# mLSTM core: keys, values and gate rows turned by VectorE in 32 by 32 blocks, decode memories updated by ScalarE and VectorE

## The edit

- VectorE turns the 12 key and value tiles with `nc.vector.transpose`, which transposes each 32 by 32 block of its operand. A 128 x 512 tile takes 16 such instructions, each of 32 partitions x 128 elements, and each writes its block to the partitions where it belongs. Seven tiles are turned behind the kv chunks 5 to 11, three behind the qo chunks 0 to 2, and the last two in halves behind the qo chunks 5, 6, 8 and 9.
- The gate rows become columns in the same way, four instructions a set, in the kv stage. The decode rates travel to all partitions through a DRAM tensor.
- The decode samples' values are turned once by VectorE, stored to DRAM as rows and loaded back on 4 groups of 8 partitions. For each sample `nc.vector.stream_shuffle` spreads its row over all partitions (128 x 1024 elements), ScalarE multiplies the row by the weighed key in four instructions of 128 x 256, and VectorE adds the result to the old memory.
- TensorE loses the transposes, the gate columns and the outer products. The query of a memory moves into the next qo chunk, behind its seventh of eight steps; the normaliser's small product and what VectorE does with it move from the stage behind into the qo stage.

```diff
@@ -245,11 +243,11 @@
         ml.top = prob_end
-        vmask = ml("vmask", [STACK, 2, NH, DV], F32R)
+        vbc = ml("vbc", [P, 2, NH * DV])
+        stok = at("stok", [STOK, DV], ml.top)
+        vrows = ml("vrows", [P, NH * DV])
+        vturn = ml("vturn", [P, 2 * NH, 32])
         qmask = ml("qmask", [P, 2, NH, DEC])
-        stok = at("stok", [STOK, DV], ml.top)
-        kst = ml("kst", [STACK, NH, P], F32R)
-        vst3 = ml("vst3", [STACK, NH, DV], F32R)
         cring = ml("cring", [P, 2, NH, DV])
@@ -644,6 +641,20 @@
                 pool.dma_start(mspread[n], g.m_rows[n:n + 1, :].to_broadcast([P, SEQ])).then_inc(s_mspread, 16)
+            pool.wait_ge(s_rexp, 1)
+            pool.dma_start(g.s_rows, srow[:].rearrange("n a b -> n (a b)")).then_inc(s_rst, 16)
+            pool.wait_ge(s_rst, 16)
+            pool.dma_start(sbc[:].rearrange("p n a b -> p (n a b)"),
+                           g.s_rows.rearrange("n k -> (n k)").unsqueeze(0).to_broadcast([P, NH * 3 * DEC])
+                           ).then_inc(s_rates, 16)
+            pool.wait_ge(s_zero, 1)
+            pool.wait_ge(s_vturn, 1)
+            for a in range(4):
+                pool.dma_start(g.v_rows.rearrange("b (i a f) -> b i a f", a=4, f=32)[:, :, a, :],
+                               vturn[32 * a + 32 - DEC:32 * a + 32]).then_inc(s_vst, 16)
+            pool.wait_ge(s_vst, 16 * 4)
+            for a in range(4):
+                pool.dma_start(vrows[32 * a:32 * a + DEC, :], g.v_rows).then_inc(s_vrow, 16)
             pool.wait_ge(s_mm, CHUNK0["qo"])
@@ -831,9 +843,22 @@
                     high(*ahead("kv", c + 2))
-            act.wait_ge(s_rows, 1)
-            nc.scalar.activation(erow, brow[:], ACT.Exp, scale=-1.0).then_inc(s_rexp, 1)
-            nc.scalar.activation(srow[:], srow[:], ACT.Exp).then_inc(s_rexp, 1)
+                if c == 4:
+                    act.wait_ge(s_rows, 1)
+                    nc.scalar.activation(srow[:], srow[:], ACT.Exp).then_inc(s_rexp, 1)
+                    nc.scalar.activation(erow, brow[:], ACT.Exp, scale=-1.0).then_inc(s_rexp, 1)
+                if c == 8:
+                    act.wait_ge(s_dml, 1)
+                    nc.scalar.activation(wcol[:], wcol[:], ACT.Exp).then_inc(s_wcol, 1)
+            def outer_product(b):
+                if b == 0:
+                    act.wait_ge(s_kw1, 1)
+                act.wait_ge(s_vbc, b + 1)
+                for n in range(NH):
+                    row = vbc[:, b % 2, n * DV:(n + 1) * DV]
+                    last = nc.scalar.activation(row, row, ACT.Copy, scale=ntmp[:, 0, n, b:b + 1])
+                last.then_inc(s_outer, 1)
+
             def decays(n):
@@ -869,14 +889,9 @@
             for c in range(COUNT["qo"]):
-                if c < NH:
-                    for i in range(3 * c, 3 * c + 3):
-                        if i % 2:
-                            turn_read(i)
                 high(*ahead("qo", c + 2))
-                if c == 4:
-                    act.wait_ge(s_dml, 1)
-                    nc.scalar.activation(wcol[:], wcol[:], ACT.Exp).then_inc(s_wcol, 1)
+                if 3 <= c < 3 + DEC:
+                    outer_product(c - 3)
                 if c in (5, 8):
@@ -1319,33 +1334,6 @@
-            def turn_tile(i):
-
-                if i >= 2:
...
             def memory_query(b):
@@ -1355,36 +1343,23 @@
-            def sample_products(b):
-                if b == 0:
-                    pe.wait_ge(s_tra, 3 * NH // 2)
...
+            def sample_norms():
+
+                pe.wait_ge(s_prod, 1)
+                nc.tensor.matmul(side[:, 0, 0:NH * DEC], ones, ntmp[:, 1].rearrange("p n b -> p (n b)"),
+                                 start=True, stop=True).then_inc(s_qns, 1)
...
                     pe.wait_ge(s_root, 1)
-                if c < NH:
-                    def turning(k):
-                        if c == 0 and k == 1:
...
+                def querying(k):
+                    if c >= NH and k == QUERIED:
+                        memory_query(c - NH)
+                    if c == 6 and k == QUERIED:
+                        sample_norms()
+
+                chunk("qo", c, X, between=querying)
@@ -1433,7 +1409,6 @@
             values(0, 0, 2)
-            memory_query(DEC - 1)
             scores(2)
@@ -1997,6 +1970,36 @@
                 nc.vector.tensor_scalar(srow[:, 2, :], mout[:, 1:], -1.0, None, ALU.mult).then_inc(s_rows, 1)
+
+            def turn_tile(i, a0=0, a1=4):
+
+                for a in range(a0, a1):
+                    blocks = kvq[32 * a:32 * a + 32, i, 0:SEQ].rearrange("p (j b t) -> p j b t", b=4, t=32)
+                    for b in range(4):
+                        rows = slice(32 * b, 32 * b + 32)
+                        if i < NH:
+                            dst = ktok[rows, :, i, 32 * a:32 * a + 32]
+                        else:
+                            n, half = divmod(i - NH, 2)
+                            dst = vtok[rows, :, n, half * P + 32 * a:half * P + 32 * a + 32]
+                        last = nc.vector.transpose(dst, blocks[:, :, b, :])
+                if a1 == 4:
+                    last.then_inc(s_turned, 1)
+
+            def rows_to_columns(out, rows):
+
+                blocks = rows.rearrange("p (j b t) -> p j b t", b=4, t=32)
+                for b in range(4):
+                    last = nc.vector.transpose(out[32 * b:32 * b + 32], blocks[:, :, b, :])
+                last.then_inc(s_cols, 1)
+
+            def column_shifts():
+                dve.wait_ge(s_cols, 2)
+                dve.wait_ge(s_mspread, 16 * NH)
+                for n in range(NH):
+                    nc.vector.tensor_tensor(wcol[:, 0:NB, n], acol[:, :, n], ends(n), ALU.subtract)
+                    last = nc.vector.tensor_tensor(wcol[:, NB:, n], ends(n)[:, 0:NB - 1], ends(n)[:, 1:NB], ALU.subtract)
+                last.then_inc(s_dml, 1)
@@ -2011,70 +2014,57 @@
                     shift_rows()
-            def gate_columns():
-                dve.wait_ge(s_cols, 1)
-                chain.did(nc.vector.tensor_copy(acol[:].rearrange("p b n -> p (b n)"), sums[:, 1, 0:16]))
...
+                    rows_to_columns(acol_wide, cv[0:32, 0:SEQ])
+                if c == 6:
+                    dve.wait_ge(s_rexp, 2)
+                    rows_to_columns(ecol_wide, u[0:32, 1, 0:SEQ])
+                if c > 4:
+                    turn_tile(c - 5)
+                if c == 7:
+                    column_shifts()
+            nc.vector.transpose(vturn[:], kvq[:, NH:3 * NH, T - 32:T]).then_inc(s_vturn, 1)
             def new_memory(b):
-                if b + 1 < DEC:
-                    mask(b + 1)
-                dve.wait_ge(s_outer, b + 1)
                 if b >= 2:
...
                                         ALU.mult)
+                dve.wait_ge(s_outer, b + 1)
                 dve.wait_ge(s_cin[b % 2], 16 * (b // 2 + 1))
...
                         out=cring[:, b % 2, n, :], in0=cring[:, b % 2, n, :], scalar=sbc[:, n, 0, b:b + 1],
-                        in1=side[:, n // 2, (n % 2) * DV:(n % 2 + 1) * DV], op0=ALU.mult, op1=ALU.add)
+                        in1=vbc[:, b % 2, n * DV:(n + 1) * DV], op0=ALU.mult, op1=ALU.add)
                 last.then_inc(s_cnew, 1)
+
+            def spread_values(b):
+                if b == 0:
+                    dve.wait_ge(s_vrow, 16 * 4)
+                if b >= 2:
+                    dve.wait_ge(s_cnew, b - 1)
+                nc.vector.stream_shuffle(vbc[:, b % 2, :], vrows[:], [b] * 32).then_inc(s_vbc, 1)
+
+            wold, wnew = sbc[:, :, 0, :], sbc[:, :, 1, :]
+
+            def sample_keys():
+                dve.wait_ge(s_rates, 16)
+                nc.vector.tensor_tensor(ntmp[:, 0], kvq[:, 0:NH, SEQ:T], wnew, ALU.mult).then_inc(s_kw1, 1)
+                dve.wait_ge(s_kw1, 1)
+                chain.link(nc.vector.tensor_tensor(nst[:], nst[:], wold, ALU.mult))
+                chain.link(nc.vector.tensor_tensor(nst[:], nst[:], ntmp[:, 0], ALU.add))
+
+            def norm_inverses():
+                dve.wait_ge(s_qns, 1)
+                flat_rs = rs[:].rearrange("p n b -> p (n b)")
+                nc.vector.tensor_scalar(flat_rs, side[:, 0, 0:NH * DEC], 1.0, None, ALU.mult).then_inc(s_qnr, 1)
+                dve.wait_ge(s_qnr, 1)
+                chain.link(nc.vector.scalar_tensor_tensor(out=flat_rs, in0=flat_rs, scalar=-1.0, in1=flat_rs,
+                                                          op0=ALU.mult, op1=ALU.max))
+                chain.link(nc.vector.tensor_tensor(rs[:], rs[:], sbc[:, :, 2, :], ALU.max))
+                chain.link(nc.vector.reciprocal(rs[:], rs[:]))
+
+            def sample_norms():
+                nc.vector.tensor_tensor(ntmp[:, 1], nst[:], kvq[:, 3 * NH:4 * NH, SEQ:T], ALU.mult).then_inc(s_prod, 1)
@@ -2125,47 +2115,36 @@
             for c in range(COUNT["qo"]):
-                if c < NH:
-                    for i in range(3 * c, 3 * c + 3):
-                        turn_read(i)
```

(123 more changed lines are left out.)

## What the kernel has to compute

```python
proj = xn @ w_in                       # q, k, v, o and 2 gates a head
b = cumsum(log_sigmoid(forget)); d = b_t - b_s + ig_s   # causal
m_t = max(b + m, max(d)); s = (q @ k.T) * exp(d - m_t)
num = exp(b + m - m_t) * (q @ C) + s @ v
qn  = exp(b + m - m_t) * (q @ n) + sum(s)
h = num / max(abs(qn), exp(-m_t))
C_new = w_old * C + sum_s w_s * outer(k_s, v_s); n_new = w_old * n + sum_s w_s * k_s
y = (sigmoid(o) * h) @ w_out
```

## The kernel as it stood

| what | value |
|---|---|
| median of 3 runs | 1316.94 us |
| lowest to highest | 1316.88 to 1317.19 us |
| the profiled execution's own time | 1317.47 us |
| its span | 1315.7 us |
| TensorE (PE) busy | 1305.8 us, 99% |
| VectorE (DVE) busy | 855.0 us, 65% |
| ScalarE (ACT) busy | 583.6 us, 44% |
| GpSimd (POOL) busy | 68.9 us, 5% |
| granted TensorE clock | 0.9 or more of full speed in every slice |
| chain that ended last | PE 95%, DVE 2%, ACT 1% |

### Profiler output for the unedited kernel

How to read it: one execution, slowest core, us unless ns; L and a number is a source line. 1 busy time by engine, 2 the same in 40 slices (tenths; PEclk the granted TensorE clock), 3 DMA queues, 4 the chain that set the end, 5 groups by cost and what they waited for, 6 DMA issues and landing times.

```text
span 1315.7 us, 25507 instructions
## 1 busy us (share of the span) xinstructions
PE 1305.8 (99%) x10944; PEld 1270.6 (97%) x10944; DVE 855.0 (65%) x1552; ACT 583.6 (44%) x1033; POOL 68.9 (5%) x104
## 2 busy tenths in 40 slices
PE   9999999999999999999999999999999999999998
PEld 7999989999999999999999987999999999999998
DVE  6437675887777775222887788698777777432385
ACT  5222354644444443222755768554434444322371
POOL 1110331000000000000012010000000000000000
PEclk9999999999999999999999999999999999999999
DMA  4543732212233234222315232221332233322231
GB/s 171 172 108 94 242 114 73 89 66 88 89 97 95 84 96 134 89 89 83 145 33 158 84 97 79 79 81 38 94 97 87 91 97 103 118 89 89 77 130 66
DMA packets 35089, 131.64 MB, mean 100 GB/s; under 512 B 4228, under 2 KB 4812, under 8 KB 34688
## 3 DMA queue, kind: packets, MB, share of 16 engines
q1 hardware_dynamic: 29520, 111.33, 26.3%
q0 software_dynamic: 5024, 18.05, 4.4%
q10 hardware_dynamic: 432, 0.64, 0.2%
HBM read 121.08 MB, written 10.05 MB: 100 GB/s over the span
## 4 chain that ended last, share of the span: by engine, by line
PE 95%; DVE 2%; ACT 1%; DMA 0%; issue 0%; ACTq 0%; DVEq 0%
PE tile L1159 24%; PE tile L1163 24%; PE tile L1161 24%; PE tile L1169 4%; PE tile L1170 4%; PE tile L1171 4%; PE side L1169 1%; PE tile L1673 1%; PE side L1170 1%; PE side L1171 1%; DMA raw<-in_w_kv 0%; DVE wL L1856 0%; PE side L1330 0%; PE sums L1208 0%; ACT wH L741 0%
## 5 line engine op out<-in xcount | busy, mean ns | idle before, releaser
L741 ACT ACTIVATE wH<-raw 128x1024 fp32r<-128x1024 f32 (+1 forms) x190 | 210.9, 1112 | 374.0 <-DMA raw<-in_w_up 143.0
L1159 PE MATMUL tile<-xH,wH 128*128 128x260 f32 x1800 | 364.4, 283 | 1.0 <-DVE u L1917 1.0
L1163 PE MATMUL tile<-xH,wL 128*128 128x260 f32 x1800 | 362.7, 283 | 0.0
L1161 PE MATMUL tile<-xL,wH 128*128 128x260 f32 x1800 | 362.2, 283 | 0.0
L1856 DVE TENSOR_TENSOR wL<-raw,wH 128x1024 fp32r<-128x1024 f32 (+1 forms) x190 | 246.1, 1296 | 153.2 <-ACT wH L741 149.1
L1159 PEld LDWEIGHTS tile<-xH,wH 128*128 128x128 f32 x1800 | 277.3, 189 | 4.2 <-DVE kvq L1904 2.6
L1163 PEld LDWEIGHTS tile<-xH,wL 128*128 128x128 f32 x1800 | 277.5, 188 | 0.0
L1161 PEld LDWEIGHTS tile<-xL,wH 128*128 128x128 f32 x1800 | 276.7, 188 | 0.0
L1904 DVE SCALAR_TENSOR_TENSOR u<-tile,rstd 128x520 f32<-128x520 f32 x96 | 67.1, 699 | 123.8 <-PE tile L1163 123.8
L1159 PE MATMUL tile<-hidH,wH 128*128 128x260 f32 x616 | 124.3, 283 | 0.0
L1163 PE MATMUL tile<-hidH,wL 128*128 128x260 f32 x616 | 123.8, 282 | 0.0
(11 more groups left out here) (462 smaller groups left out, 1896.2 us busy)
## 6 DMA issues: line engine op xcount, KB each, us to landing
raw<-in_w_up SPq DMA_DIRECT2D x88, 512.0 KB, 3.6
raw<-in_w_down SPq DMA_DIRECT2D x32, 704.0 KB, 4.1
raw<-in_w_ple SPq DMA_DIRECT2D x16, 512.0 KB, 5.3
raw<-in_w_qo SPq DMA_DIRECT2D x12, 512.0 KB, 3.7
raw<-in_w_qkv SPq DMA_DIRECT2D x12, 512.0 KB, 3.6
raw<-in_w_kv SPq DMA_DIRECT2D x10, 512.0 KB, 3.7
cring<-in_c_in POOLq DMA_DIRECT2D x8, 512.0 KB, 4.5
out_c_s<-cring POOLq DMA_DIRECT2D x8, 512.0 KB, 3.3
```

The source lines that it names most:

```text
L741: nc.scalar.activation(wH[j][:, 0:n], raw[j][:, 0:n], ACT.Copy).then_inc(s_high, 1)
L1159: nc.tensor.matmul(out[:, q, 0:HT], wh, x[0][:, k, tokens(q)], start=first, stop=False)
L1161: nc.tensor.matmul(out[:, q, 0:HT], wh, x[1][:, k, tokens(q)], start=False, stop=False)
L1163: mm = nc.tensor.matmul(out[:, q, 0:HT], wl, x[0][:, k, tokens(q)], start=False, stop=last)
```

## On the chip

The kernel needs nearly the same time, 0.47% more.

| what | before | after |
|---|---|---|
| median | 1316.94 us (5 runs, 1316.72 to 1317.19) | 1323.18 us (5 runs, 1322.25 to 1323.53) |
| ratio to before | | 1.0047, 95% interval 1.0036 to 1.0057 |
| span of the profiled execution | 1315.7 us | 1321.4 us |
| TensorE busy | 1305.8 us | 1296.5 us |
| TensorE not busy | 9.9 us | 24.9 us |

The account below looks back on a forecast made before the run. The prediction took TensorE, busy throughout each q and o projection chunk, to set the end as long as VectorE keeps up: 1316.9 - 14.3 removed + 1.8 for query waits = 1304.4 us, range 1301.5 to 1309.5.

Parts of the forecast that it names:

- part of the fixed time overlaps between neighbours. I estimate 0.20 to 0.26 us a transpose, 3.2 to 4.2 us a tile: VectorE's turning of tiles: about 1.07 ns an element over 0.13 us fixed, partly hidden, for 192 transposes of 32 x 128.
- It just fits, with a lag of one to three microseconds ... VectorE can be some 3.8 us late: Kv chunks: a tile fits VectorE's 3.81 us idle time, lag building over ten tiles; 3.8 us late before weights are missed.
- The mid-chunk query then waits now and then; I allow 1.8 us in all: Chunks that update a memory: TensorE's query, moved within the chunk, sometimes waits for VectorE; 1.8 us added to the time.
- VectorE has ... 6.6 us, against ... 6.52 on TensorE: Memory-updating chunks: VectorE's memory work 0.70 + 1.2 + 1.8, shuffle 1.2, half a tile 1.7; TensorE's 5.77 + 0.75.
- Removed: 14.3 us, all of it on the path: TensorE's q and o projections: 10.5 us of tile and gate-row turning plus 3.8 us of memory-update products leave the time.
- If a transpose took twice the upper estimate ... about 1337 us: Slower rival: about 0.5 us a transpose, 8 us a tile, ten chunks 4 us late, TensorE stands 35 us; slower: 0.04.
- the gap of 3.81 us: VectorE's idle time in a kv chunk before the change, which the forecast meant to fill with one tile's transposes.

## Looking back

### Why the prediction was wrong

**The main cause of the outcome.** VectorE could not turn the tiles beside its other work. Sixteen transposes of 32 x 128 elements, one tile, take 5.05 us. With the read of a chunk and the low part of the weights (1.95 us) VectorE needs 7.0 us a chunk, where TensorE needs 5.77. It fell behind in ten chunks, and TensorE stood 15.0 us more than before. With the tiles turned by TensorE again and all else as changed, the kernel took 1308.2 us; with VectorE's turning it took 1323.2. The forecast was 1304.4 us, range 1301.5 to 1309.5.

**The step that failed: "part of the fixed time overlaps between neighbours. I estimate 0.20 to 0.26 us a transpose, 3.2 to 4.2 us a tile".** The length of one was a small miss: a copy of 16 elements a row in 0.15 us and a subtraction of 1024 in 1.23 give 1.07 ns an element over 0.13 us, so 0.27 us, and 0.303 was measured. The overlap was the large one. Each transpose began 0.316 us after the one before, with nothing hidden, because each wrote to other partitions than its predecessor. Plain maxima with the same operands began every 0.296 us, so the turning is not what forbids it. Ordering the same 192 transposes so that every second one kept its predecessor's input and output partitions brought a tile from 5.04 to 4.05 us and the kernel to 1311.95 us. The Trainium skill, VectorE: DVE Perf Modes, section Two Vector instructions with no wait between them, states this as a model: an operation whose input or output starts in another group of 32 partitions than the last one used is held until every earlier one has finished. This case's runs agree, with 0.316 us held and about 0.19 us, worked out from the 4.05, not held.

**"It just fits, with a lag of one to three microseconds ... VectorE can be some 3.8 us late".** By the upper estimate a kv chunk on VectorE came to 1.95 + 4.2 = 6.2 us, a lag of 0.4 us a chunk; measured, it was 7.0 us, 1.2 us a chunk, for ten chunks. The slack was gone by the third, and TensorE then waited about 1 us before each chunk (8.5 us in all).

The price of a tile was not the whole miss. In the reordered kernel a tile took 4.05 us, inside the estimate, and the time of 1311.95 us was still above the range. Two things explain why; they are read from the traces, and no run took either away alone. First, the sum left out VectorE's other new work in these ten chunks: a set of gate rows (1.28 us), the column differences (0.60), the turning of the samples' values (0.37), the samples' weighed keys (0.68) and the first shuffle (1.20), 4.1 us by the starts in the timeline. VectorE did not idle there, so each delayed what came behind. Second, 3.8 us is the slack of the weights, and the first new memory has less. From its read of a chunk to the end of the memory VectorE needs 3.64 us (122.03 to 125.67), and TensorE asks for it after seven of eight steps of a chunk, 7/8 of 5.77 = 5.05 us: an estimated 1.4 us of slack. In the changed kernel TensorE stopped at 121.27, so its chunk had begun near 116.2 and VectorE's read at 122.03 was 5.8 us late: that gives a wait of 4.4, and 4.45 was measured. In the reordered kernel the same working gives a read 5.05 us late and a wait of 3.65, and 3.70 was measured.

**"The mid-chunk query then waits now and then; I allow 1.8 us in all".** The queries waited 6.6 us, 4.45 of them at the first one. That wait had a second price, which the sum did not hold at all: the granted clock fell to 0.50 and stayed there for about 5.3 us of work. With 36 matmuls of no use put into the wait the clock stayed at 1.00 and the time fell by 2.9 us, to 1320.3. The Trainium skill, TensorE: Matmul & The Clock Gate, Part 1, says that the array's clock is halved by default and that activity releases it; the trace agrees, with the fall from 1.00 to 0.50 in the wait and the return to 1.00 once TensorE worked.

**"VectorE has ... 6.6 us, against ... 6.52 on TensorE" in the chunks that update a memory.** Measured 7.3 to 7.5 us where half a tile is turned: the shuffle took 1.35 us and not 1.2, half a tile 2.5 us and not 1.7. With six of the eight shuffles cut to 32 elements the kernel gained 2.6 us: a second cost, not the first.

**"Removed: 14.3 us, all of it on the path".** The size holds. With the tiles still turned by TensorE the rest of the change gave 8.7 us, where the sum had 4.1 us for the gate rows and 3.8 for the products, and about 1.2 (4 x 0.31) in its chunk prices for the samples' small transposes; a chunk with three tiles took 7.07 us there against 5.77, so the twelve tiles stood for another 5.2 us, 13.9 in all. In the changed kernel TensorE's busy time fell by 9.3 us only, in part because some of it ran at half the clock. But what leaves TensorE leaves the time only while no other engine takes longer, as the forecast itself said.

**"If a transpose took twice the upper estimate ... about 1337 us".** The mechanism of this rival is what came, at 1.2 times the upper estimate and not twice. The odds of 0.04 for a slower kernel were far too small for a step that, at 4.2 us a tile, was already over the gap of 3.81 us.

**Open.** With two tiles a transpose (96 of 32 x 256 elements, 436 ns each) the kernel took 1309.7 us, about 5 us above the forecast. Its queries waited 3.6 us where 1.8 were allowed, and some 6 us of work at half the clock behind the first wait cost about 3 us, an estimate; together that is most of it. The first wait was 2.57 us. VectorE stood for 1.66 us of that, mostly for a weight chunk that landed late beside GpSimd's bulk copies, and no run took those copies away. Neither has the order that avoids the hold been tried together with the longer transposes.

### What to carry to other kernels

When work moves to an engine with gaps, price it by the interval at which such operations start in their real order and places, and not by the interval of neighbours in other places: a string of 32-partition operations that hop from one group of partitions to the next hides none of its fixed part. Make such operations fewer and longer, or order them so that they stay in one place. Then add up everything the engine gets in those chunks, small operations too, and ask of each consumer how late it may be served: here the weights could be 3.8 us late and the first memory about 1.4. And if a gap of 3.81 us is to take 3.2 to 4.2 us of work in ten chunks in a row, the case in which it does not fit belongs in the sum, together with the clock that TensorE loses in one long wait.

### What the runs showed of the hardware

- A 32 x 128 float32 transpose on VectorE took 303 ns, 32 x 256 took 436 ns, 128 x 256 took 445 ns (one instance): the number of partitions hardly counts, the elements in a row do.
- VectorE operations that keep to the same partitions overlapped by some 0.08 us (0.16 us long, one every 0.075 us). Transposes that changed the output's partitions each time did not overlap at all: 303 ns long, one every 316 ns; plain ones on the keys were 283 ns long, one every 296 ns.
- One wait of 4.45 us on TensorE brought the granted clock to 0.50, waits of 3.70 and 2.57 us did so in two other kernels, and 36 useless matmuls of 260 columns in the first of these waits made the kernel 2.9 us faster.
